# A gap behind every block of 8 rows of a weight unit in memory

**Trace summary.** One profiled execution on the slowest core, in us unless ns is written; L12 is line 12 of the kernel. 1 busy time (PEld: TensorE's weight loads), 2 busy tenths in 40 slices (PEclk: granted clock), 3 DMA queues, 4 the chain that ended last, 5 costly groups with the idle time before them and its releaser, 6 DMA issues.

```text
span 920.2 us, 10945 instructions; the slowest of 8 cores (912.6 to 920.2 us)
## 1 busy us (share of the span) xinstructions
PE 845.6 (92%) x4387; PEld 447.4 (49%) x4387; DVE 247.2 (27%) x443; ACT 210.0 (23%) x341; POOL 29.9 (3%) x31
## 2 busy tenths in 40 slices
PE   8999999999999999999999999999998777677765
PEld 6667786656666766567753343323332222111111
DVE  4766444234455444722121020000000000000001
ACT  4624341213332143655211130010000001000000
POOL 5400000000001000000000000000000000000000
PEclk9999999999999999999999988878888999998898
DMA  8978757789879999799999999999999999999993
GB/s 271 336 257 223 210 199 234 270 271 305 289 258 300 311 317 319 232 302 343 327 292 340 334 333 347 338 340 341 340 316 342 346 337 333 343 343 329 344 344 111
DMA packets 58017, 277.58 MB, mean 302 GB/s; under 512 B 6992, under 2 KB 7152, under 8 KB 40496
## 3 DMA queue, kind: packets, MB, share of 16 engines
q1 hardware_dynamic: 57568, 276.09, 90.9%
q0 software_dynamic: 400, 0.80, 0.3%
HBM read 275.03 MB, written 0.52 MB: 299 GB/s over the span
## 4 chain that ended last, share of the span: by engine, by line
PE 73%; DMA 23%; DVE 1%; ACT 1%; SPq 1%; issue 1%; DVEq 0%; ACTq 0%
PE ps L581 72%; DMA w_pair<-in_w 16%; DMA w_raw<-in_w 7%; PE ps L628 1%; DVE w_lo L1452 0%; SPq L492 0%; SPq L503 0%; DVEq L1447 0%; DVE y L1875 0%; ACT w_hi L1083 0%; ACT probs L1154 0%; ACT junk L1230 0%; PE ps L804 0%; SPq L498 0%; SPq L497 0%
## 5 line engine op out<-in xcount | busy, mean ns | idle before, releaser
L581 PE MATMUL ps<-w_pair,h_gained 128*64 128x512 f32 x552 | 150.4, 689 | 15.3 <-DMA w_pair<-in_w 15.3
L581 PE MATMUL ps<-w_pair,hidden 128*64 128x512 f32 x280 | 78.7, 687 | 38.0 <-DMA w_pair<-in_w 37.9
L581 PE MATMUL ps<-x_hi,w_hi 128*128 128x512 f32 x256 | 101.4, 400 | 3.3 <-ACT w_hi L1092 1.6
L1452 DVE TENSOR_TENSOR w_lo<-w_raw,w_hi 128x1024 fp32r<-128x1024 f32 x55 | 72.1, 1321 | 117.9 <-ACT w_hi L1083 117.4
L581 PE MATMUL ps<-x_hi,w_lo 128*128 128x512 f32 x256 | 99.2, 391 | 0.0
L581 PE MATMUL ps<-x_lo,w_hi 128*128 128x512 f32 x256 | 99.0, 391 | 0.0
L581 PEld LDWEIGHTS ps<-w_pair,h_gained 128*64 128x64 f32 x552 | 41.5, 153 | 105.0 <-issue 79.1
L581 PE MATMUL ps<-w_raw,own_x 128*64 128x512 f32 x400 | 91.8, 597 | 0.5 <-DVE merge_gates L1784 0.5
L1083 ACT ACTIVATE w_hi<-w_raw 128x1024 fp32r<-128x1024 f32 x55 | 57.5, 1054 | 77.7 <-DMA w_raw<-in_w 50.7
L581 PEld LDWEIGHTS ps<-w_pair,hidden 128*64 128x64 f32 x280 | 19.8, 150 | 93.9 <-DMA w_pair<-in_w 56.1
L1827 DVE TENSOR_SCALAR up_out<-ps,rstd_h 128x512 f32<-128x512 f32 x11 | 8.3, 751 | 194.6 <-PE ps L581 194.6
(11 more groups left out here) (301 smaller groups left out, 927.2 us busy)
## 6 DMA issues: line engine op xcount, KB each, us to landing
w_pair<-in_w SPq DMA_DIRECT2D x136, 1024.0 KB, 26.4
w_raw<-in_w SPq DMA_DIRECT2D x231, 512.0 KB, 9.5
w_raw<-in_x_tok SPq DMA_DIRECT2D x8, 512.0 KB, 8.8
x_in<-in_x_t SPq DMA_DIRECT2D x7, 512.0 KB, 12.9
x_in<-in_x_t SPq DMA_DIRECT2D x2, 256.0 KB, 5.0
w_raw<-in_w SPq DMA_DIRECT2D x2, 256.0 KB, 5.9
cmp_in_k<-cmp_in_k SPq DMA_DIRECT2D x2, 256.0 KB, 5.6
cmp_in_v<-cmp_in_v SPq DMA_DIRECT2D x2, 256.0 KB, 7.1
```

Of the source, the lines that this page charges most:

```text
L581: return nc.tensor.matmul(o, l, r, start=start, stop=stop, skip_group_check=True)
L1452: tt(low[r][:], raw[r][:], whi[p][:].bitcast(F32), SUB).then_inc(lo_ready, 1)
```

**Starting point.**

| | before |
|---|---|
| median of three runs | 921.76 us (921.41 to 941.25) |
| the profiled execution, its own time | 921.95 us |
| its span, slowest core (3) | 920.2 us |
| spans of the 8 cores | 912.6 to 920.2 us |
| TensorE matmul busy | 845.6 us (92%) |
| VectorE, ScalarE, GpSimd busy | 247.2, 210.0, 29.9 us |
| read from HBM, per core | 275.03 MB |
| chain of work that ended last | TensorE 73%, DMA 23% |
| paired weight loads | 136 of 1024 KB, 26.4 us from issue to landing |
| single weight loads | 231 of 512 KB, 9.5 us from issue to landing |

**Computes.**

```python
def hybrid_mixer(xn, w_in, ...):
    proj = xn @ w_in                                   # 2048 x 10800
    ...
    ya = oa @ w_proj_a                                 # 1024 x 2048
    ...
    yb = ob @ w_proj_b                                 # 1024 x 2048
    merged = jax.nn.sigmoid(merge_a) * ya + jax.nn.sigmoid(merge_b) * yb
    return merged @ w_out                              # 2048 x 2048

def swiglu(h, w_gate, w_up, w_down):                   # 2048 x 5632, 2048 x 5632, 5632 x 2048
    return (jax.nn.silu(h @ w_gate) * (h @ w_up)) @ w_down

def reference(x, ...):
    h = x
    for l in range(DEPTH):                             # DEPTH = 1
        mix = hybrid_mixer(rms_norm(h, pre_mix_g[l]), ...)
        h = h + rms_norm(mix, post_mix_g[l])
        ff = swiglu(rms_norm(h, pre_ffn_g[l]), w_gate[l], w_up[l], w_down[l])
        h = h + rms_norm(ff, post_ffn_g[l])
    return h
```

**Change tried.** The stream is stored as 16 blocks of 8 rows per unit, each block followed by an unused stretch of 4 KB (in a pair: 8 rows of 8 KB, and a stretch of 8 KB). The loads skip these stretches. Values, sizes and order of the loads, slots and waits stay. The tokens' own units (X) keep their layout.

```diff
                 if UNITS_IN[u] == 2:
-                    both = w[u:u + 2].rearrange("a p c -> (a p c)").rearrange("(p c) -> p c", p=P)
-                    sp.dma_start(pair[r][:], both).then_inc(landed[r], 16)
+                    both = w[u:u + 2].rearrange("a g c -> (a g c)").rearrange("(g c) -> g c", g=16)[:, 0:16 * UNIT]
+                    sp.dma_start(pair[r][:], both.rearrange("g (b c) -> g b c", b=8)).then_inc(landed[r], 16)
+                elif name == "X":
+                    sp.dma_start(raw[r][:], x_tok[q]).then_inc(landed[r], 16)
                 else:
-                    sp.dma_start(raw[r][:], x_tok[q] if name == "X" else w[u]).then_inc(landed[r], 16)
+                    sp.dma_start(raw[r][:], w[u][:, 0:8 * UNIT].rearrange("g (b c) -> g b c", b=8)).then_inc(landed[r], 16)
...
-                sp.dma_start(raw[SLOT_OF[0]][:, half], w[0, :, half]).then_inc((first_w, landed[SLOT_OF[0]])[k], 16)
+                sp.dma_start(raw[SLOT_OF[0]][:, half], w[0][:, 0:8 * UNIT].rearrange("g (b c) -> g b c", b=8)[:, :, half]).then_inc((first_w, landed[SLOT_OF[0]])[k], 16)
...
+    skewed = np.zeros((len(STREAM), 16, 9 * UNIT), np.float32)
+    for u in range(len(STREAM)):
+        if UNITS_IN[u] == 2:
+            skewed[u:u + 2].reshape(16, 18 * UNIT)[:, 0:16 * UNIT] = stream[u:u + 2].reshape(16, 16 * UNIT)
+        elif UNITS_IN[u] == 1:
+            skewed[u, :, 0:8 * UNIT] = stream[u].reshape(16, 8 * UNIT)
+    stream = skewed
```

**Outcome.** Slower: a run takes 25.7% more time than it did.

| | before | after |
|---|---|---|
| median | 921.41 us (5 runs) | 1157.33 us (5 runs) |
| ratio | | 1.2566, 95% interval 1.254 to 1.2592 |
| the profiled execution, its own time | 921.95 us | 1157.33 us |
| its span, slowest core | 920.2 us (core 3) | 1155.5 us (core 2) |
| spans of the 8 cores | 912.6 to 920.2 us | 1094.8 to 1155.5 us |

A forecast was written before the change was run, and what follows sets the result against it. The prediction took the weight stream to bound the kernel where the change acts. From 921.8 us it subtracted 4 us (3 us from 460 to 700 us, perhaps 1 us later), giving 918 us, range 899 to 926 us; within 2% 0.83.

The forecast's parts named there:

- the weight stream sets the end: Where the change acts, weights bound the kernel: DMA engines busy 0.99 to 1.00 from 460 to 880 us.
- 1% of rate in the second half is worth 4.4 us: About 141 MB from 460 to 880 us and some 8 MB after; all on the path while TensorE has idle time.
- a quicker stream buys nothing: Before 460 us TensorE works nearly without a gap, so a quicker transfer there buys next to nothing.
- can act through the memory's rate alone: Weight loads: no byte, transfer or instruction removed; only the distance between the 16 places read at once changes.
- each engine still reads 8 rows that lie one behind the other: Weight loads: every DMA engine keeps reading 8 consecutive rows, in pieces of 4 or 8 KB.
- The gain of 4 us that the forecast was made of: Only dips go: 460 to 700 us rises from 332 to about 336 GB/s, worth 3 us; perhaps 1 us later.
- the rival of gains up to 904 us by a better distance: Power-of-two distance sets the rate ceiling: 4% more rate takes away 18 us; faster by over 2% given 0.13.
- The conclusion that the ceiling comes from something else than the distance: Undisturbed slices run at 340 to 347 GB/s; best single-unit slice, 343, is no lower than most with pairs.
- The rival of a slower end, 935 us by 3% less rate: Last half: spread blocks collide more between two streams sharing a memory; 13 us later; slower by over 2% given 0.04.

**Why the prediction was wrong.**

The outcome first: a weight load that moves the same bytes in the same pieces ran at 240 GB/s and not at 340, and the main cause is the shape of the load's access pattern, whose outermost count on the source side fell from 128 rows to 16 blocks of 8 rows, while the destination kept 128. With the blocks at the same 36 and 72 KB, but a pattern of 128 rows, the kernel took 922.0 us; with no gaps at all, but the pattern of 16 x 8 rows, it took 1136.5 us.

- **That the weight stream sets the end: right.** The share of the queue that carries the weights went from 90.9% to 98.4% of the span and TensorE's waits for weight units from 56.2 to 194.8 us; the chain of waits has DMA at 58% where it had 23%.
- **That 1% of rate in the second half is worth 4.4 us: about right for a small change, too small for this one.** With the pairs loaded by three levels, 128 rows outermost, the two stretches from 460 to 880 us moved 1.1% less than in the kernel with 128 rows at the same places in two levels (330 and 333 GB/s against 332 and 339), and it took 928.1 us against 922.0: 6 us, where the price of 4.4 us gives 5. In the changed kernel the 149 MB that the kernel before moved after 460 us need 616 us at 242 GB/s, where they need about 442 us at the old 337: 174 us more. But the rate fell in the first half as well, where the prediction saw that a quicker stream buys nothing and did not ask what a slower one costs: by 460 us the changed kernel had moved 111 MB (241 GB/s on the mean), and the kernel before 128 MB (279 GB/s). The missing 18 MB are another 73 us at 242 GB/s. Together that is about 247 us; the spans differ by 235. A transfer with slack is worth nothing when it gets faster, and much when it gets slower.
- **That the change "can act through the memory's rate alone": the step that failed.** The prediction took the load for the same instruction with other addresses, because bytes, pieces and instructions were equal in number. The diff shows otherwise: `rearrange("g (b c) -> g b c", b=8)` makes a source of three levels, 16 blocks, 8 rows and the floats of a row, where two levels stood, 128 rows and their floats; a gap behind every 8 rows can't be written as one step of 128. (Where the gap was moved behind the whole unit, the same split into 16 x 8 rows came out as 128 rows again, and the kernel took 920.0 us.) The trace shows it in the time of one issue, 536 ns against 323, and in the 8 KB pieces, of which 61% took 307 to 311 ns before and none under 324 ns after.
- **That "each engine still reads 8 rows that lie one behind the other": taken from the intention of the change, not from a row.** No row tells which rows an engine takes. The Trainium skill, "DMA: Bandwidth & Descriptors", section "The descriptor swizzle", has each engine of a load onto 128 partitions take 4 partitions and the 4 that lie 32 further, all behind one port of SBUF. By the section "Why a DMA increments its semaphore by 16 and not by 1" of the same page of the Trainium skill, the outermost counts of both sides choose the number of engines, the largest up to 16 that divides both; that is 16 in both kernels, and the DMA share of 1.02 of 16 engines agrees, so fewer engines are not the cause. By the port map in the Trainium skill, "SBUF — State Buffer", section "Door 1: The DMA port swizzle", engines that took 8 neighbouring partitions each would meet in twos at a port if they kept in step. The runs fit such a split (with 128 outermost on both sides 330 to 340 GB/s in two or three levels, with 16 outermost 214 to 253 from 460 us on), but none shows the ports, and engines in step ordered three runs the wrong way round: transfers of 16 rows onto 16 neighbouring partitions took 1150.3 us, onto partitions 8 apart 1186.4 and onto partitions 7 apart 1211.8, where the third was expected to be the fastest.
- **The gain of 4 us that the forecast was made of, and the rival of gains up to 904 us by a better distance: nothing of either.** At 36 and 72 KB with a pattern of 128 rows the rates were 332 and 339 GB/s, those of the kernel before, and the ratio of the times was 1.0013 (1.0001 to 1.0024). Slices of 329 and 333 GB/s stayed. The conclusion that the ceiling comes from something else than the distance held, but one of its two reasons was misread: the slice with 343 GB/s that was taken for one of single units runs from 414 to 437 us, the first pair was issued at 310.7 us, and 93% of that slice's bytes went in the 8 KB pieces of pairs.
- **The rival of a slower end, 935 us by 3% less rate: right in sign alone; the rate fell by 28% and not by 3%, and for another reason.** Distances of 40 and 64 KB with the pattern of 16 x 8 rows took 1148.9 and 1161.4 us, within 1% of the 1157.3 us at 36 KB, so collisions by distance are not what it was.
- **The range of 899 to 926 us** priced only the rate of the memory. The load's form had no term in it.

Open: why the DMA engines serve this form so slowly, and whether it is the count of 16 itself or its mismatch with 128 at the destination. Three levels as such don't do it (928.1 us with 128 outermost). Transfers of 16 rows onto 16 partitions, where the two counts match, were slow as well (1150.3 us, rows and order of the data kept), but they are also eight times as many and an eighth as large. Loads that change only the dealing of rows to engines, with the number and size of the transfers kept, were not tried. Nor is 240 GB/s a fixed rate of the form: on the slowest core of the changed kernel the single loads moved 319 GB/s from 318 to 347 us, while the seven other cores moved 238 to 278 GB/s from 320 to 340 us, and nothing here tells why.

**What to carry to other kernels.**

Read a changed load as the pattern that it becomes, outermost count first, and not as the addresses that it touches; here 128 rows outermost on both sides kept the rate. Put a gap behind every row rather than behind every block if a gap is wanted. Compare the time of one issue on the sync engine between two kernels: a jump in the minimum, here from 323 to 536 ns, says that the load is another instruction, even where packets and bytes agree. To price a worse stream, count the part of the span where it was hidden too: of the 247 us worked out above, 73 came from there.

**What the runs showed of the hardware.**

- Loads of 4 and 8 KB pieces by patterns of 16 x 8 source rows onto 128 partitions ran at 238 to 253 GB/s from 460 us on, on the slowest core, with the engines busy all the time; with 128 outermost on both sides they ran at 330 to 340. The DMA share showed 1.02 in the slow ones: pieces overlap in the records.
- With 128 rows outermost, most pieces take one and the same time: from 460 to 880 us 61% of the 8 KB pieces of the kernel before took 307 to 311 ns and 80% of its 4 KB pieces 156 to 160 ns, with means of 387 and 193. With 16 x 8 rows the medians were 547 and 266 ns, and no 8 KB piece took less than 324 ns.
- A load can be slowed by the loads around it. In three kernels whose pairs went by eight transfers of 16 rows, the single loads kept their form, and their 4 KB pieces went from a median of 159 ns ahead of the first pair to 271, 294 and 298 ns among the pairs.
- Blocks of 8 rows that lie 32 and 64 KB apart without a gap, or 36 and 72 KB apart with one behind every row, made a difference of at most 0.24% in the time, with 128 rows outermost in both.
- The shortest issue of a two-level load of 128 rows took 323 ns, of three levels with 128 outermost 367, of 16 x 8 rows 536. Transfers of only 16 rows were not cheaper: 311, 492 and 319 ns at least, with medians of 432, 574 and 574 ns that hold waiting too.
- TensorE's mean granted clock was 0.77 from 880 to 1100 us in the changed kernel, between the two levels of 1.2 and 2.4 GHz, where the kernel before had 0.93 from 700 to 880 us. TensorE was busy for 140 of those 220 us and otherwise waited for DMA, so the clock didn't set the end. That the waiting lowered the clock is not shown: the kernel before also had 0.79 in a stretch in which TensorE never stopped.

```profile
550.00:640.00 90.00, 90.00 (x346) 31.45 (x344) 4.68 (x8) 6.65 (x12) 0.00 (x0) 0.79 0.99 340
```
